# Weighted sums one pack later in TensorE's order, with four buffers of weights

## What was changed

In iteration p TensorE waited for exponential p, computed the scores of pack p+2, ran the fills of p and then the weighted sums of pack p. Now it runs the weighted sums of pack p-1 at that place, and one more iteration at the end takes the last pack. PT has four buffers instead of three, and ScalarE's exponential p waits for the sums of p-4 instead of p-3. `plan` follows the new order of banks; `done`, which it now also returns, is not used.

```diff
--- before.py
+++ after.py
@@ -130,26 +130,28 @@
         for q in range(parts):
             lo, hi = 8 * q // parts, 8 * (q + 1) // parts
             before.setdefault(points[-1] if parts == 1 else points[q], []).append((f, lo, hi))
-    ten, held, place, prev = [], [], {}, {}
+    ten, done, held, place, prev = [], [], [], {}, {}
 
     def begin(key):
         place[key] = len(held) % NSUM
         prev[key] = held[-NSUM] if len(held) >= NSUM else None
         held.append(key)
 
-    for p in range(len(packs)):
+    for p in range(len(packs) + 1):
         for f, lo, hi in before.get(p, []):
             if lo == 0:
                 begin(("f", f))
             if hi == 8:
                 ten.append(("f", f))
-        for u in sorted({u for u, _ in packs[p]}):
-            if first[u] == p:
+                done.append(p)
+        for u in sorted({u for u, _ in packs[p - 1]}) if p > 0 else []:
+            if first[u] == p - 1:
                 begin(("u", u))
-            if last[u] == p:
+            if last[u] == p - 1:
                 ten.append(("u", u))
+                done.append(p)
     prev = {k: -1 if v is None else ten.index(v) for k, v in prev.items()}
-    return us, packs, first, last, fills, before, ten, prev, place
+    return us, packs, first, last, fills, before, ten, done, prev, place
 
 
 def build_program():
@@ -738,7 +740,7 @@
                             E.wait_ge(s_spill[i], 16 * (NTB * NNM // 4))
                         E.wait_ge(s_gates, 8)
 
-            us, packs, first, last, fills, before, ten, prev, place = plan()
+            us, packs, first, last, fills, before, ten, done, prev, place = plan()
             at = {k: i for i, k in enumerate(us)}
             t_of = {t: i for i, t in enumerate(ten)}
             fat = {f[:3]: i for i, f in enumerate(fills)}
@@ -805,7 +807,7 @@
                 sb = lambda n, s, d=F32: st.enter_context(nc.sbuf_tensor("m_" + n, list(s), d))
                 qA = [qA0, sb("qA1", [68, 8, TB], BF16)]
                 qS = sb("qS", [128, 8, TB], BF16)
-                PT = [sb(f"PT{i}", [128, 512 * max(SLOTB)], BF16) for i in range(3)]
+                PT = [sb(f"PT{i}", [128, 512 * max(SLOTB)], BF16) for i in range(4)]
                 U = [sb(f"U{i}", [128, 4, 63]) for i in range(2)]
                 tmp = [sb(f"tmp{i}", [128, 4, 64]) for i in range(2)]
                 rw = sb("rw", [128, 2, 16])
@@ -861,7 +863,7 @@
                             m.then_inc(s_score, 1)
 
                         def weighted(p):
-                            pt = PT[p % 3]
+                            pt = PT[p % 4]
                             for b, (un, pieces) in enumerate(packs[p]):
                                 kind, tb, h = us[un]
                                 g = h // 4
@@ -929,8 +931,9 @@
                         E.wait_ge(s_kaug, 32)
                         scores(0)
                         scores(1)
-                        for p in range(len(packs)):
-                            E.wait_ge(s_exp, p + 1)
+                        for p in range(len(packs) + 1):
+                            if p < len(packs):
+                                E.wait_ge(s_exp, p + 1)
                             if p + 2 < len(packs):
                                 if us[packs[p + 2][0][0]] == ("S", 0, 0) or p + 2 == first[at["S", 0, 0]]:
                                     E.wait_ge(s_ks, 32)
@@ -938,7 +941,8 @@
                                 scores(p + 2)
                             for f, lo, hi in before.get(p, []):
                                 fill(f, lo, hi)
-                            weighted(p)
+                            if p > 0:
+                                weighted(p - 1)
 
                     @block.scalar
                     def _(E):
@@ -949,9 +953,9 @@
                                     E.activation(out=xn[:, s, :], in_=x1t[0][:, s, :], func=AF.Square, accum_out=ss[:, s:s + 1]).then_inc(s_ssq0, 1)
                             n = 512 * (len(pk) - 1) + sum(q[2] - q[1] for q in pk[-1][1])
                             E.wait_ge(s_score, p + 1)
-                            if p >= 3:
-                                E.wait_ge(s_pv, pack_banks[p - 3])
-                            E.activation(out=PT[p % 3][:, 0:n], in_=slot[p % len(SLOTB)][:, 0:n], func=AF.Exp).then_inc(s_exp, 1)
+                            if p >= 4:
+                                E.wait_ge(s_pv, pack_banks[p - 4])
+                            E.activation(out=PT[p % 4][:, 0:n], in_=slot[p % len(SLOTB)][:, 0:n], func=AF.Exp).then_inc(s_exp, 1)
 
                     @block.vector
                     def _(E):
```

## The computation

```python
o_c = jnp.einsum('bgthn,bgnd->btghd', p_c.astype(vc.dtype), vc)        # C: 255 compressed keys
imp = jnp.einsum('bgtn,jn->bgtj', p_c.sum(axis=3), overlap)            # block scores from C
_, idx = lax.top_k(score, n_sel)                                        # 16 blocks for S
p_s = masked_softmax(s.reshape(sh[:4] + (-1,)), mask_s).reshape(sh)
o_s = jnp.einsum('bgthnk,bgtnkd->btghd', p_s.astype(v_sel.dtype), v_sel)
o_w = jnp.einsum('bgthk,bgkd->btghd', p_w.astype(vwb.dtype), vwb)       # W: 512 keys
return gb[..., 0:1] * o_c + gb[..., 1:2] * o_s + gb[..., 2:3] * o_w
```

## Baseline

| | us |
|---|---|
| time, median of 3 runs | 2539.11 (2528.46 to 2546.61) |
| the profiled execution's own time | 2536.93 |
| its span on the slowest core | 2535.2 |
| TensorE matmul busy | 2224.0 (88%) |
| ScalarE busy | 1258.4 (50%) |
| VectorE busy | 1214.4 (48%) |
| GpSimd busy | 726.2 (29%) |
| first and last exponential of the attention start | 534.2 and 1447.7 |

### One profiled run, no edit

One profiled execution on the slowest core, in us unless ns is written; L12 is line 12 of the kernel. 1 busy time (PEld: TensorE's weight loads), 2 busy tenths in 40 slices (PEclk: granted clock), 3 DMA queues, 4 the chain that ended last, 5 costly groups with the idle time before them and its releaser, 6 DMA issues. The chain is left out here.

```text
span 2535.2 us, 55292 instructions; the slowest of 8 cores (2506.9 to 2535.2 us)
## 1 busy us (share of the span) xinstructions
PE 2224.0 (88%) x18771; PEld 1455.8 (57%) x18771; DVE 1214.4 (48%) x2829; ACT 1258.4 (50%) x1942; POOL 726.2 (29%) x658
## 2 busy tenths in 40 slices
PE   7888889977887888888888789999999999999998
PEld 7444444455555555555555556666666666666665
DVE  0456666447654444434331235555555555555554
ACT  1355444436567888888889712222223223232322
POOL 0533882035543333222222221111111111111111
PEclk9999998868899999999999989999999999999999
DMA  8941425245778221102040252101000000000000
GB/s 228 188 142 57 168 99 125 64 97 98 124 139 141 60 71 49 49 26 71 18 151 18 79 179 101 35 35 34 34 34 27 32 28 35 31 22 33 34 18 34
DMA packets 62780, 190.69 MB, mean 75 GB/s; under 512 B 10384, under 2 KB 34328, under 8 KB 59352
## 3 DMA queue, kind: packets, MB, share of 16 engines
q1 hardware_dynamic: 53168, 138.40, 17.2%
q0 software_dynamic: 9344, 48.77, 10.9%
HBM read 172.99 MB, written 61.60 MB: 93 GB/s over the span
## 5 line engine op out<-in xcount | busy, mean ns | idle before, releaser
L954 ACT ACTIVATE m_PT<-m_slot 128x1024 bf16<-128x1024 f32 (+2 forms) x768 | 722.9, 976 | 189.0 <-PE m_sum L882 53.7
L1287 ACT ACTIVATE f_A<-f_ring,pv 128x256 f32<-128x256 f32 x352 | 166.9, 474 | 760.2 <-PE f_ring L1251 760.2
L851 PE MATMUL m_slot<-m_qS,arena_k 128*128 128x512 bf16 (+3 forms) x1152 | 334.5, 365 | 59.0 <-ACT m_PT L954 45.5
L1332 DVE SCALAR_TENSOR_TENSOR f_t<-f_ring,pv,f_A 128x256 f32<-128x256 f32 x352 | 170.2, 484 | 441.2 <-ACT f_A L1287 441.2
L882 PEld LDWEIGHTS m_sum<-arena_w,m_PT 128*128 128x128 bf16 x5424 | 259.9, 99 | 153.4 <-issue 40.3
L882 PE MATMUL m_sum<-arena_w,m_PT 128*128 128x65 bf16 x5424 | 292.1, 196 | 32.7 <-DVE m_tmp L1000 18.7
L1374 POOL TENSOR_TENSOR mf_x1t<-mf_x1t,mf_tmpo 128x512 f32<-128x512 f32 x44 | 54.4, 1268 | 569.5 <-DVE mf_tmpo L1313 569.4
L1059 POOL TENSOR_TENSOR mf_x1t<-mf_x1t,m_tmp 128x256 f32<-128x256 f32 x128 | 92.7, 724 | 354.1 <-DVE m_tmp L1000 353.7
L1334 DVE SCALAR_TENSOR_TENSOR f_t<-f_ring,pv,f_t 128x256 f32<-128x256 f32 x352 | 170.3, 484 | 37.8 <-DVE f_t L1332 1.4
L418 PE MATMUL p_big<-p_hT,arena_q 128*128 128x512 bf16 x768 | 186.2, 394 | 0.0
L917 PE MATMUL m_sum<-mf_arena_t 128*128 128x512 bf16 x448 | 152.7, 381 | 2.2 <-DVE mf_arena_t L1018 1.1
(11 more groups left out here) (263 smaller groups left out, 4090.0 us busy)
## 6 DMA issues: line engine op xcount, KB each, us to landing
p_wr<-w_ada POOLq DMA_DIRECT2D x8, 2304.0 KB, 9.9
w_ffn_scratch<-w_ffn POOLq DMA_DIRECT2D x22, 768.0 KB, 15.6
arena_x<-x SPq DMA_DIRECT2D x32, 512.0 KB, 6.6
mf_arena_t<-x SPq DMA_DIRECT2D x32, 512.0 KB, 11.3
out<-mf_arena_t SPq DMA_DIRECT2D x32, 512.0 KB, 2.7
mf_x1t<-out SPq DMA_DIRECT2D x11, 1024.0 KB, 5.7
out<-mf_x1t SPq DMA_DIRECT2D x11, 1024.0 KB, 4.1
p_wr<-w_ada SPq DMA_DIRECT2D x4, 2048.0 KB, 12.2
```

The lines of the kernel that those rows point to most:

```text
L851: m = E.matmul(out=o, lhsT=ksT[:, g, kt * 128:(kt + 1) * 128], rhs=qS[:, h, c0:c1], start=(i == 0), stop=not dg, skip_group_check=True)
L954: E.activation(out=PT[p % 3][:, 0:n], in_=slot[p % len(SLOTB)][:, 0:n], func=AF.Exp).then_inc(s_exp, 1)
L1287: E.activation(out=A0[k % 3][:], in_=ring[place["G", fb, c] % 4][:, 0:TBF], func=AF.Identity, scale=fw(0, c)).then_inc(s_A, 1)
L1332: E.scalar_tensor_tensor(out=tt[k % 3][:], in0=G[:, 1:TBF + 1], scalar=fw(1, c), in1=A0[k % 3][:], op0=ALU.mult, op1=ALU.add).then_inc(s_t ...
```

## On the chip

Change in run time: +1.6%.

The changed kernel takes 2579.44 us (median of 5 runs) against 2539.11 us: ratio 1.0158, 95% interval 1.0108 to 1.0208. It is slower by about 40 us, where 2541 us with a range of 2528 to 2558 was predicted. Runs in which the cores of one die ran at a visibly lower granted clock are left out of every ratio here; some medians still hold them. The profiled execution took 2579.44 us.

What follows compares the result with a forecast made beforehand. In the attention stage ScalarE's exponentials were taken to set the pace from 1000 us on, with TensorE the nearer limit before; nothing is removed, so 2539.1 + 0.4 + 1.1 gives about 2541 us, range 2528 to 2558.

Steps and rivals of the forecast that it cites:

- VectorE's late releases: Attention stage: TensorE's five waits for VectorE to free banks, 18.7 us, were to change by a few us either way.
- the order gains nothing at ScalarE: Attention stage: TensorE's waits for ScalarE, 45.5, 19.9 and 12.1 us, were to stay, as delayed sums still follow the wait.
- the price of the delay itself, 0.4 + 1.1 us: Attention stage: 0.4 us for one batch of sums after the last exponential, 1.1 us for VectorE getting units a pack later.
- The rival named: Attention stage: 32 one-point fills each hold TensorE 1.05 us, 34 us in all, near 2572 us; slower by over 1%: 0.11.

## Review

### Why the prediction was wrong

- **Main cause of the outcome.** The changed kernel takes 2579.44 us against 2539.11 us because VectorE reads a finished unit of attention (one branch of one head) only behind a selection of 16 blocks, about 5.3 us, and a normalisation of 1.22 us, once in each of six token blocks, while TensorE waits for that unit's bank of sums. TensorE's waits for these reads went from 18.7 us in 5 places to 54.8 us in 13. Behind the first 200 packs, where four of the six waits lie, the attention stage took 650.5 us against 613.0 us before. With the selection alone put back behind the read, that part took 626.9 us, and the whole stage fell from 952.1 to 923.5 us, against 912.6 us before. The new list of banks and reads, put alone into the old kernel, made it 2.7 per cent slower (ratio 1.0274); the delayed sums and four buffers with the old list took 619.1 us in that part.
- **The step that failed: VectorE's late releases, "moved by a pack against the fills, they may change by a few us either way".** The prediction took the 18.7 us of late releases as a number that would stay near itself. They grew by 36.1 us (54.8 less 18.7). The diff moved the line of `plan` that lists a unit as finished to p + 1, and not that of the fills, so 98 of the 281 entries of the list stand elsewhere. VectorE's side jobs are hung on that list by position, and an engine that works through one queue pays for the order. The Trainium skill, "PSUM — Partial Sum Buffer", section "Engine vs sequencer instructions", says that the queues of ScalarE, VectorE and GpSimd are strictly first in, first out. The trace agrees: one such read began at 1130.97 us, behind the normalisation, though TensorE had ended the unit before 1125.8 us.
- **Right: the order gains nothing at ScalarE.** The prediction said that the wait for an exponential, and the scores behind it, keep their place. The waits of TensorE for ScalarE were 45.5, 19.9 and 12.1 us before and 37.2, 20.4 and 10.1 us after, and the sums' own wait for an exponential 0.4 and 0.6 us. The exponentials' busy time stayed at 723 us. (The 1024 ns that the prediction puts down for one exponential are those of the full 128 x 1024 shape, 1023 ns in the trace; its row shows the mean of all shapes, 976 ns.)
- **Mis-sized: the price of the delay itself, 0.4 + 1.1 us.** The casts (transfers of GpSimd's queue that convert the last stage's weights) meet a load in block 2. With them moved away and the old list of banks and reads, the kernel with delayed sums and four buffers spent 914.4 us in the stage, against 898.7 us for the old order with three buffers: 15.7 us. All of it lies in the first 200 packs, 294.0 against 276.9 us. There the fills, which still run at the old place and find the bank or the data they need less than a pack behind them, waited 19.4 us in 12 places for VectorE, against 4.0 us in 5 (medians of the cores). How the 15.7 us divide between the delay and the fourth buffer was not tried.
- **The rival named came near in time (2572 us), but not as it happened in the changed kernel.** It had 32 short fills (the plan has 33) waiting about 1 us each for a reader one pack late. Such waits do arise when the sums are delayed and the old list is kept: 22.2 us in 16 places on one core. In the slowest core of the changed kernel the transposes of finished heads, the fills that waited longest for VectorE, waited 5.6 us in 4 places; the loss came in six long waits ahead of weighted sums. That its time is near the measured one is luck.
- **Not foreseen: each wait costs more than its length.** The granted clock was 1.00 ahead of a wait of 6.36 us, 0.84 in the 8 us that hold it and 0.92 in the next 27 us, and a pair of score matmuls took 1.04 us where it had taken 0.59 us. With the selection alone put back, the four long waits behind the first 200 packs fell from 26.1 to 8.5 us, 17.6 us less, and that part of the stage got 23.6 us shorter.
- **The spread between cores is another matter.** One load of 512 KB landed in 13.6 us on one core and 44.7 us on another of the same run. Moving the casts that it meets brought the cores of the kernel before from 28.3 to 12.2 us apart, but left 46.1 us between the stages of the changed kernel and of the one before.

### What to carry to other kernels

When a change shifts when things finish, print the order in which the engine that frees the buffers will take them, before and after, and look for long side jobs that are placed by a count in that list and not by what they depend on. A release that stands behind a 5 us job in a queue can cost the waiting engine those 5 us, however many packs lie between the two uses of the buffer on paper. The Trainium skill, "Perfetto Trace Analysis", section "Identifying Performance Opportunities", says that one gap repeated over a stretch can mean too few buffers in SBUF or PSUM; here it showed with four banks in both kernels and the same bank reused at the same distance, and putting one job elsewhere in a list brought TensorE's waits for these reads from 54.8 to 33.5 us.

### What was not expected of the hardware

The same 512 KB load in block 2 took 7.6 to 11.6 us with none of the 768 KB casts of GpSimd's queue beside it, and from 13 to 49 us beside them, in cores that run the same program. A stall of 23.42 us left TensorE at a granted clock of 0.50 in the 20 us window that holds most of it and 0.90 in the next.
